# Where TensorE's semaphore waits stand: in front of a matmul group, or in its first matmul

## The diff under test

A new class `Weights` is used on TensorE in place of `Once`. Waits for a buffer that the matmul writes (`free`) or for data that it streams (`on`) are attached to the first matmul of a group. Waits for what is loaded as weights, and for everything else that is read, stay instructions in front. A value reached through `on` is kept in `held`, apart from `reached`: a later `wait_ge` doesn't count it, and is left out only where an earlier `wait_ge` covered it. The other bank users (the transposes, `late_columns`, `late_gate`, `out_projection`) are changed as `chunk` is.

```diff
+class Weights(Once):
+
+
+    def __init__(self, engine):
+        super().__init__(engine)
+        self.held = {}
+
+    def on(self, instruction, sem, value):
+
+        if value > max(self.reached.get(id(sem), 0), self.held.get(id(sem), 0)):
+            self.held[id(sem)] = value
+            instruction.wait_op(sem, value, "sem-ge")
+        return instruction
+
+    def free(self, instruction, before):
+
+        return instruction if before is None else self.on(instruction, before[0], before[1])
+
+
...
-    def take(self, engine, what, sem, value):
+    def take(self, what, sem, value):
+
         b = self.turn[what]
-        if self.left[b] is not None:
-            engine.wait_ge(self.left[b][0], self.left[b][1])
-        self.left[b] = (sem, value)
-        return self.tensors[b]
+        before, self.left[b] = self.left[b], (sem, value)
+        return self.tensors[b], before
...
-            pe = Once(e)
+            pe = Weights(e)
             banks = Banks(banks6, TURN)
...
             def chunk(x, c):
                 width = 256 if c == 1 else 512
                 c0 = (1280, 0, 1792, 256, 768)[c]
-                bank = banks.take(pe, ("chunk", x, c), s_eC, c_count(x, c))
+                bank, before = banks.take(("chunk", x, c), s_eC, c_count(x, c))
                 pe.wait_ge(s_eT0, x // 2 + 1)
                 pe.wait_ge(s_eT1, x // 2 + 1)
                 for k in range(8):
                     pe.wait_ge((s_castq if c in (0, 2) else s_castk)[k], 1)
                     mm = e.matmul(bank[:, 0:width], xnT[(x // 2) % 2][:, k, (x % 2) * 128:(x % 2 + 1) * 128],
                                   w_in[:, k, c0:c0 + width], start=(k == 0), stop=(k == 7))
+                    if k == 0:
+                        pe.free(mm, before)
                     if k == 3 and c != 1:
                         yield
                 mm.then_inc(s_C, 1)
                 yield
 
             def query_transposes(x):
-                bank = bf(banks.take(pe, ("queries", x), s_eQX, x - 1))
+                bank, before = banks.take(("queries", x), s_eQX, x - 1)
                 pe.wait_ge(s_qk, x + 1)
                 for j in range(8):
                     c0 = j * 128 if j < 4 else 1152 + (j - 4) * 128
-                    tr = e.transpose(bank[:, j * 128:(j + 1) * 128], qk_bf[:, c0:c0 + 128], idb[:])
+                    tr = e.transpose(bf(bank)[:, j * 128:(j + 1) * 128], qk_bf[:, c0:c0 + 128], idb[:])
+                    if j == 0:
+                        pe.free(tr, before)
                 tr.then_inc(s_QX, 1)
...
             def scores(G):
                 n, _, kind, src, t, _ = FLAT[G]
                 dst = pss[G % 2]
-                pe.wait_ge(s_P, G - 1)
                 pe.wait_ge(s_g1, 1)
                 pe.wait_ge(s_eQX, n + 1)
                 pe.wait_ge(s_eQY, t + 3 if src == "tile" else 2)
@@ -853,22 +888,22 @@
                     for g in range(2):
                         rows = slice(64 * g, 64 * g + 64)
                         mm = e.matmul(dst[:, g * 512:(g + 1) * 512].rearrange("p (j i) -> p j i", j=4), k[rows], q[rows, 0:4, :], start=True, stop=True)
+                        if g == 0:
+                            pe.on(mm, s_P, G - 1)
                 else:
                     k = kTb[:, t % RK] if src == "tile" else kcTb[:, :, t * 128:(t + 1) * 128]
                     for pr in range(4):
                         for g in range(2):
                             rows = slice(64 * g, 64 * g + 64)
                             mm = e.matmul(dst[:, g * 512 + pr * 128:g * 512 + (pr + 1) * 128], k[rows, pr, :], q[rows, 4 + pr, :], start=True, stop=True)
+                            if pr == 0 and g == 0:
+                                pe.on(mm, s_P, G - 1)
                 mm.then_inc(s_S, 1)
 
             def values(G):
                 n, i, kind, src, t, extra = FLAT[G]
                 first = i == 0 if kind == "A" else i == NA[n]
                 last = i == (NA[n] - 1 if kind == "A" else len(SLOTS[n]) - 1)
-                if first and kind == "A":
-                    pe.wait_ge(s_oB, n)
-                elif first:
-                    pe.wait_ge(s_oA, n + 1)
                 if extra is None:
                     pe.wait_ge(s_P, G + 1)
                 else:
@@ -881,6 +916,10 @@
                     at = h if kind == "A" else HEADS_B.index(h)
                     mm = e.matmul(po[:, c0:c0 + 65], P[:, G % RP, at * 128:(at + 1) * 128], v[:, hv, 0:65],
                                   start=(first and h % 4 == 0), stop=last, skip_group_check=True)
+                    if first and h == 0 and kind == "A":
+                        pe.on(mm, s_oB, n)
+                    elif first and h == 0:
+                        pe.on(mm, s_oA, n + 1)
                 mm.then_inc(s_PV, 1)
...
                     g, jj = divmod(j, 4)
                     pe.wait_ge(s_P, G0[NT])
                     pe.wait_ge(s_xn2T, 4 * blk + 4)
-                    pe.wait_ge(s_sg, J - 1)
                     pe.wait_ge(d_wg[g], 16)
                     for k in range(8):
                         mm = e.matmul(pg[J % 2], wg[g][:, k, jj * 128:(jj + 1) * 128], xn2T[blk % 2][:, k, :], start=(k == 0), stop=(k == 7))
+                        if k == 0:
+                            pe.on(mm, s_sg, J - 1)
                     mm.then_inc(s_pg, 1)
-                    pe.wait_ge(s_hid, J - 1)
                     pe.wait_ge(d_wu[g], 16)
                     for k in range(8):
                         mm = e.matmul(pu[J % 2], wu[g][:, k, jj * 128:(jj + 1) * 128], xn2T[blk % 2][:, k, :], start=(k == 0), stop=(k == 7))
+                        if k == 0:
+                            pe.on(mm, s_hid, J - 1)
                     mm.then_inc(s_pu, 1)
 
                     if blk == 0 and j == 1:
@@ -950,12 +991,13 @@
                     for h in range(2):
                         Y = (4 * blk + tt) * 2 + h
                         pe.wait_ge(s_oB, NT)
-                        pe.wait_ge(s_y1, Y - 1)
                         for j in range(NJ):
                             pe.wait_ge(s_hid, blk * NJ + j + 1)
                             pe.wait_ge(d_wd[j // 4], 16)
                             mm = e.matmul(pd[Y % 2], actT[:, j, tt * 128:(tt + 1) * 128], wd[j // 4][:, j % 4, h * 512:(h + 1) * 512],
                                           start=(j == 0), stop=(j == NJ - 1))
+                            if j == 0:
+                                pe.on(mm, s_y1, Y - 1)
                         mm.then_inc(s_pd, 1)
```

More of the change, by code:

```diff
@@ L702, in late_columns @@
             def late_columns():
-                bank = banks.take(pe, ("columns",), s_mod2, 1)
+                bank, before = banks.take(("columns",), s_mod2, 1)
                 pe.wait_ge(s_acc, 16)
@@ L707, in late_columns @@
                     mm = e.matmul(bank[:, 2 * b:2 * b + 2], stage[2][:, b * 128:(b + 1) * 128], ones[:, 0:2], start=True, stop=True)
+                    if b == 0:
+                        pe.free(mm, before)
                 mm.then_inc(s_col, 1)
             def late_gate(h):
-                bank = banks.take(pe, ("gate", h), s_eM, h + 1)
+                bank, before = banks.take(("gate", h), s_eM, h + 1)
                 pe.wait_ge(s_acc, 24)
-                e.matmul(bank[:], ones[:], stage[2][:, h * 512:(h + 1) * 512], start=True, stop=True).then_inc(s_col, 1)
+                mm = e.matmul(bank[:], ones[:], stage[2][:, h * 512:(h + 1) * 512], start=True, stop=True)
+                pe.free(mm, before).then_inc(s_col, 1)
             def xn_transposes(p, h):
-                bank = bf(banks.take(pe, ("xnT", p, h), (s_eT0, s_eT1)[h], p + 1))
+                bank, before = banks.take(("xnT", p, h), (s_eT0, s_eT1)[h], p + 1)
                 pe.wait_ge(s_xn, 2 * p + 2)
@@ L722, in xn_transposes @@
                     for i in range(2):
-                        tr = e.transpose(bank[:, k * 256 + i * 128:k * 256 + (i + 1) * 128],
+                        tr = e.transpose(bf(bank)[:, k * 256 + i * 128:k * 256 + (i + 1) * 128],
                                          xn_bf[:, i, (4 * h + k) * 128:(4 * h + k + 1) * 128], idb[:])
+                        if k == 0 and i == 0:
+                            pe.free(tr, before)
                 tr.then_inc(s_T, 1)
@@ L746, in query_transposes @@
                     c0 = j * 128 if j < 4 else 1152 + (j - 4) * 128
-                    tr = e.transpose(bank[:, j * 128:(j + 1) * 128], qk_bf[:, c0:c0 + 128], idb[:])
+                    tr = e.transpose(bf(bank)[:, j * 128:(j + 1) * 128], qk_bf[:, c0:c0 + 128], idb[:])
+                    if j == 0:
+                        pe.free(tr, before)
                 tr.then_inc(s_QX, 1)
             def key_transposes(x):
-                bank = bf(banks.take(pe, ("keys", x), s_eQY, x + 1))
+                bank, before = banks.take(("keys", x), s_eQY, x + 1)
                 pe.wait_ge(s_qk, x + 1)
                 for j in range(5):
```

(18 more changed lines are left out.)

## The computation

```python
    h = _modulate(_rms_norm(x, norm1_g[l]), sh1, sc1)
    hc = _modulate(_rms_norm(ctx, norm1_g[l]), csh1, csc1)
    q_a, k_a, v_a, q_b, k_b, v_b = _in_proj(h, w_in[l])
    q_ac, k_ac, v_ac, q_bc, k_bc, v_bc = _in_proj(hc, w_in[l])
...
    o_a = _window_gqa_latent(q_a, k_a, v_a, k_ac, v_ac, sink_a[l])
    o_b = _neighbourhood_latent(q_b, k_b, v_b, k_bc, v_bc, rpb_b[l])
    x_new = x + g1 * _merge(o_a, o_b, on_a[l], on_b[l], w_out[l])
    h2 = _modulate(_rms_norm(x_new, norm2_g[l]), sh2, sc2)
    x_new = x_new + g2 * _swiglu(h2, w_gate[l], w_up[l], w_down[l])
```

## The kernel as it stood

| what | us |
|---|---|
| median of 3 runs | 1855.98 |
| fastest and slowest of them | 1852.42, 1904.57 |
| the profiled execution, its time | 1852.27 |
| the same, span of the slowest core | 1850.6 |
| TensorE matmul busy | 1711.2 (92%) |
| VectorE busy | 925.5 (50%) |
| ScalarE busy | 794.1 (43%) |
| chain that ended last: TensorE | 62% |
| chain that ended last: issue (engine waited for nothing shown) | 8% |
| TensorE busy in 300 to 700 us (attention) | 359.98 of 400 |
| TensorE busy in 1015 to 1400 us (feed-forward) | 385.00 of 385 |

### One profiled run, no edit

One profiled execution on the slowest core, in us unless ns is written; L12 is line 12 of the kernel. 1 busy time (PEld: TensorE's weight loads), 2 busy tenths in 40 slices (PEclk: granted clock), 3 DMA queues, 4 the chain that ended last, 5 costly groups with the idle time before them and its releaser, 6 DMA issues.

```text
span 1850.6 us, 32248 instructions; the slowest of 8 cores (1841.9 to 1850.6 us)
## 1 busy us (share of the span) xinstructions
PE 1711.2 (92%) x12538; PEld 847.5 (46%) x12538; DVE 925.5 (50%) x1673; ACT 794.1 (43%) x1364; POOL 59.5 (3%) x81
## 2 busy tenths in 40 slices
PE   5887899989989999987789999999999999999999
PEld 2443444454444444444434444444444444444444
DVE  1376788878867777776333332333323333233212
ACT  2567888868878888887521010110101101011010
POOL 0101000000000000001100000000000000000000
PEclk8998999999999999998899999999999999999999
DMA  8954333332224222149790202102021020210101
GB/s 268 297 180 115 91 118 118 118 107 95 73 73 116 73 73 72 50 101 193 140 194 22 104 12 87 50 33 93 12 86 52 32 94 12 84 53 23 69 1 69
DMA packets 62611, 168.97 MB, mean 91 GB/s; under 512 B 5632, under 2 KB 22656, under 8 KB 62464
## 3 DMA queue, kind: packets, MB, share of 16 engines
q1 hardware_dynamic: 43904, 144.04, 22.4%
q0 software_dynamic: 18560, 22.87, 8.5%
HBM read 156.21 MB, written 33.55 MB: 103 GB/s over the span
## 4 chain that ended last, share of the span: by engine, by line
PE 62%; ACT 16%; issue 8%; DVE 8%; DMA 5%; SPq 1%; ACTq 0%; DVEq 0%; POOLq 0%
PE p_po L957 16%; PE p_pss L939 16%; PE p_pss L934 16%; ACT t_P L1162 8%; PE p_fb L770 4%; PE p_fb L735 3%; DMA t_stage<-w_mod 1%; DVE t_ms L1224 1%; PE p_pss L861 1%; ACT t_junk L970 1%; PE p_po L882 1%; ACT t_sq L1018 1%; ACT t_junk L1046 1%; PE p_pss L691 1%; DVE t_P L1261 1%
## 5 line engine op out<-in xcount | busy, mean ns | idle before, releaser
L1176 ACT ACTIVATE t_sg<-p_pss 128x512 f32<-128x512 f32 x176 | 105.1, 597 | 782.9 <-PE p_pss L934 765.7
L1162 ACT ACTIVATE t_P<-p_pss 128x1024 bf16<-128x1024 f32 x378 | 379.0, 1016 | 107.8 <-PE p_pss L855 59.5
L939 PE MATMUL p_pss<-t_xn2T,t_wu 128*128 128x512 bf16 x1408 | 334.3, 380 | 5.8 <-DVE t_actT L1511 5.8
L934 PE MATMUL p_pss<-t_xn2T,t_wg 128*128 128x512 bf16 x1408 | 333.0, 379 | 0.0
L1511 DVE TENSOR_TENSOR t_actT<-p_pss,t_sg 128x512 bf16<-128x512 f32 x176 | 121.7, 691 | 410.7 <-PE p_pss L939 403.9
L957 PE MATMUL p_po<-t_wd,t_actT 128*128 128x512 bf16 x1408 | 305.2, 379 | 0.0
L735 PE MATMUL p_fb<-t_w_in_bf,t_xnT 128*128 128x512 bf16 (+1 forms) x1168 | 267.0, 363 | 5.5 <-ACT t_raw L1006 2.6
L939 PEld LDWEIGHTS p_pss<-t_xn2T,t_wu 128*128 128x128 bf16 x1408 | 138.0, 98 | 173.1 <-issue 7.9
L957 PEld LDWEIGHTS p_po<-t_wd,t_actT 128*128 128x128 bf16 x1408 | 137.8, 98 | 166.1
L934 PEld LDWEIGHTS p_pss<-t_xn2T,t_wg 128*128 128x128 bf16 x1408 | 136.6, 98 | 159.4 <-issue 0.5
L1521 DVE TENSOR_TENSOR t_tmp<-p_po,t_g_bc 128x512 f32<-128x512 f32 x64 | 44.3, 692 | 219.0 <-PE p_po L957 219.0
(11 more groups left out here) (153 smaller groups left out, 1494.6 us busy)
## 6 DMA issues: line engine op xcount, KB each, us to landing
t_stage<-w_mod SPq DMA_DIRECT2D x24, 1024.0 KB, 9.9
t_xt<-x SPq DMA_DIRECT2D x32, 512.0 KB, 5.1
t_xres<-x SPq DMA_DIRECT2D x32, 512.0 KB, 3.9
xs_scratch<-t_xres SPq DMA_DIRECT2D x32, 512.0 KB, 3.0
t_xin<-xs_scratch SPq DMA_DIRECT2D x32, 512.0 KB, 4.6
t_xrs<-xs_scratch SPq DMA_DIRECT2D x32, 512.0 KB, 3.5
out<-t_xrs SPq DMA_DIRECT2D x32, 512.0 KB, 2.6
t_ebias<-biasB POOLq DMA_DIRECT2D x21, 256.0 KB, 6.1
```

The source lines that it names most:

```text
L934: mm = e.matmul(pg[J % 2], wg[g][:, k, jj * 128:(jj + 1) * 128], xn2T[blk % 2][:, k, :], start=(k == 0), stop=(k == 7))
L939: mm = e.matmul(pu[J % 2], wu[g][:, k, jj * 128:(jj + 1) * 128], xn2T[blk % 2][:, k, :], start=(k == 0), stop=(k == 7))
L1162: act.on(e.activation(P[:, G % RP, :], pss[G % 2][:], AF.Exp), s_S, G + 1).then_inc(s_P, 1)
L1176: act.on(e.activation(sg[:], pg[J % 2], AF.Silu), s_pg, J + 1).then_inc(s_sg, 1)
```

## Timing with the edit

Change in run time: -0.32%.

The changed kernel took 1848.77 us in the median of 8 runs, the kernel before 1854.83 us in the median of 8 runs beside it. The ratio is 0.9968, with a 95% interval of 0.9955 to 0.998: 5.9 us faster (1854.83 x 0.0032). The forecast was 1848 us. Executions in which the cores of one die, or of both, ran at a lower granted clock are left out of this ratio and of all others here.

A forecast was written before the change was run, and what follows sets the result against it. The prediction took TensorE to bound the kernel in both the attention and feed-forward stages. Its terms, -5 - 5 + 2 = -8 us, led from 1856 to 1848 us, with a range of 1825 to 1862 us.

The forecast's parts named there:

- No gain in the feed-forward stage: Feed-forward matmul groups: next loads already start 0.22 us ahead and waits stand at each boundary, so nothing was counted.
- A weight load made while the wait for a buffer is open: Attention stage, 28 scores-buffer and 17 output-buffer waits: loads started during them save at most 10 us; 5 us counted.
- A boundary without a wait instruction where the wait is already met: Attention stage, 0.09 us gap before some 378 scores groups: 34 us, mostly put down to other causes; 5 us counted.
- Restored waits: Values waits for t_P again at most tiles, and the down projection for hid; met long before, 2 us lost.
- The strongest way to a slower end: Attention stage: each of some 378 restored waits in values costs 0.05 us, 19 us in all, ending at 1875 us.

## Afterwards

### Why the prediction was right, and which step of it was wrong

The prediction, 8 us less than 1856 us, came out: the kernel took 5.9 us less, 1848.77 us, with an interval of the ratio (0.9955 to 0.998) that gives 4 to 8 us. The main cause is the time that TensorE needs to start once an open wait is released. With a wait instruction in front it was 135 ns from the semaphore's update to the first matmul, and 106 to 111 ns more for each further wait instruction between them. With the wait in the group's first weight load it was 46 ns. With practically the same set of waits put in front again the kernel took 8.9 us more than the changed one (1.0016 against 0.9968 of the kernel before). About 125 groups on each core started in this way in the changed kernel, and the sum of these times, from update to matmul, fell from 35.7 to 15.5 us. Less than half of it reached the end: 5.9 us in time for 20.2 us in the sum, and 8.9 us for 35.2 - 15.5 = 19.7 us between the kernel with the waits in front again and the changed one. As an estimate from the counts, 125 x 0.089 = 11 of these 19.7 us are the shorter wake-up, and most of the rest is that some 60 groups no longer have two or three wait instructions behind each other; no run took the two apart.

Point by point:

- No gain in the feed-forward stage: right. Groups still start 1.72 us apart. From the first feed-forward matmul to the end the cores took 938.7 us, and 938.8 us with all waits in front again, so that the place of the waits makes nothing here (the kernel before took 940.2 us, with errors of 0.4 to 0.8 us).
- A weight load made while the wait for a buffer is open, 45 times, 5 us: the mechanism was wrong and the size near. The load does not run ahead of an open wait. All 1189 attached waits stand on LDWEIGHTS and none on MATMUL, and the first load of the transposes of `xn` starts behind the end of the copy that frees the bank. What is saved is the wake-up of 135 - 46 = 89 ns. The count of 45 was too low as well: it took two kinds of wait, 28 on the scores buffer and 17 on the output buffer, and left out the six shared banks. The trace has 125 groups that start at 46 ns. For one of them, the transposes of `xn`, two wait instructions stood behind each other, 200 ns were saved at each of 11 places, and that alone is 2.2 us of local time.
- A boundary without a wait instruction where the wait is already met, 5 us from the gap of 0.09 us before scores: wrong, nothing came of it. The gap is there in both kernels (0.09 us before, 0.10 us after). The median step into scores stayed at 152 ns from transposes and at 312 ns from the input projection, each 96 ns over the pitch of the matmul ahead of it (56 and 216 ns); most of that the prediction had rightly put down to something that stays, as it named the change to half-height weights. With 1569 more met waits placed ahead of the open ones, the changed kernel took only 2.0 us more, 1.3 ns each.
- Restored waits, which the change puts back in front of later groups, 2 us lost: near. Without them the kernel took 1.9 us less than the changed one, with intervals that overlap.
- The strongest way to a slower end, 0.05 us for each of 378 restored waits in values: it did not come. 450 restored waits together cost 1.9 us, 4 ns each.

So the sum held in part by luck: one term that was not there (5 us for met waits) stood in for open waits that I hadn't counted. The list of waits of the kernel before names the banks' releases too, and I could have counted them:

```profile
PE p_fb L770 <- DVE t_kTb L1249: 9.7, 12, 2.0
...
PE p_fb L723 <- ACT t_vaug L1012: 4.4, 12, 1.4
```

The page "TensorE: Matmul & The Clock Gate" of the Trainium skill, in "Step-by-step: what each phase is for", says that TensorE's reorder window pulls LDWEIGHTS ahead of matmuls in flight, when the row groups don't conflict or the load goes to the background weight buffer. This trace agrees as long as the load itself has no open wait: in the feed-forward stage the loads start 0.21 us ahead of their matmuls. With an open wait in the load, it started behind the release: 0.05 us after the copy's end at the transposes of `xn`, and 0.05 us after the exponential's at scores.

What stays open: why 3.6 us of shorter release times before values, with the wait for `t_P` (the exponentials that values loads as weights) attached as well, brought nothing that is seen at the end (0.9970 against 0.9958 of the kernel before, with intervals that overlap); how the gain is shared among the scores buffer (1.1 us with this wait alone attached, not told apart from nothing), the output buffer and the banks; and why one more met wait directly behind each open one cost 5.4 us for only 5.9 us more in the sum, a larger share than the change gave back.

### What to carry to other kernels

Count the waits that are still open when the engine comes to them; only these are worth moving, at 89 ns each here, and what arrives at the end is a part of it (less than half here, and for the wait before values nothing that could be told from noise). Order matters more than number: the wait that opens last should be the last thing ahead of the work, or in the load itself, and waits that are long met should stand ahead of it, where 1569 of them cost 1.3 ns each in the mean, instead of 106 ns for one directly behind an open wait. Look in the instruction records at which instruction a wait has landed on before counting on work that is to run ahead of it.

### What the runs showed of the hardware

- From the semaphore's update to the first matmul: 46 ns with the wait in the weight load, 135 ns with one wait instruction in front, 241 to 246 ns with two, 346 to 357 ns with three. The record of such an instruction is 51 ns long. The page "Advanced Engine Details and Errata" of the Trainium skill, in "Miscellaneous Facts", gives 50 to 100 ns for reading a semaphore from the sequencer; the 51 ns lie in that range, while the step of 106 to 111 ns that a further wait adds is above it.
- Weight loads for half-height matmuls (64 of 128 rows) behind full-height ones cost 96 ns at the boundary, with or without a wait there (steps of 152 against 56 ns, 312 against 216 ns), while full-height loads behind full-height matmuls cost nothing visible (1.72 us for 8). The way back costs about as much: from scores to the full-height matmuls of values the median step is 149 ns behind 128 columns and 319 ns behind 512, again against 56 and 216 ns. That the height is the reason is read from these steps; no run changed it alone.
